# The SSD skip term from TensorE to ScalarE and VectorE, with a chunk load and a state update moved

## The diff under test

- The skip term is no longer a matmul with a diagonal matrix. ScalarE multiplies x by the skip factors in four passes for each unit (`skips`, into `xD`), and `join` on VectorE adds first `xD`, out of PSUM, and then `t1`. PSUM is released to `between` after the first of these (`joined`), where it had been after the only addition (`mixed`).
- The load of HGRN chunk c+1 is issued in tick 2c, ahead of the SSD loads of that tick. It was the load of chunk c+2 behind them; the early load of chunk 2 before the loop is gone.
- The update of the SSD state (`update` on TensorE, `advance` on VectorE) stands at the end of the tick, behind the last level, the normalisation and the HGRN scaling.

```diff
--- before.py
+++ after.py
@@ -1888,7 +1888,7 @@
         E, L = s.sb("E", [P, 4, GT, P]), s.sb("L", [P, 2, SHG, P])
         CB, Btok = s.sb("CB", [P, 2, P]), s.sb("Btok", [P, 2, P])
         xdt, xw = s.sb("xdt", [P, 2, SHG, HP]), s.sb("xw", [P, 2, SHG, HP])
-        t1, direct, o = s.sb("t1", [P, GT, P]), s.sb("direct", [P, SG, GT, P]), s.sb("o", [P, 4, GT, P])
+        t1, xD, o = s.sb("t1", [P, GT, P]), s.sb("xD", [P, 2, GT, P]), s.sb("o", [P, 4, GT, P])
         sq, rs, state = s.sb("sq", [P, 2, GT, P]), s.sb("rs", [P, P]), s.sb("state", [P, SG, SHG, HP])
         A, Bm = s.sb("A", [ROWS, N], F32R), s.sb("Bm", [ROWS, 2, 4, CH], F32R)
         nrow, lrow = s.sb("nrow", [SH, 2, CH]), s.sb("lrow", [SH, 2, CH])
@@ -1915,8 +1915,8 @@
         u_in, e_in, b_in, s_out = s.sems("u_in", 4), s.sems("e_in", 4), s.sems("b_in", 2), s.sems("s_out", 4)
         crossed, turned, spread, expd, moved, widened, xtimed, weighted, etimed = (
             s.sem(n) for n in ("crossed", "turned", "spread", "expd", "moved", "widened", "xtimed", "weighted", "etimed"))
-        intered, scaled, skipped, yed, mixed, gated, squared, added, summed, logged, rooted, normed = (
-            s.sem(n) for n in ("intered", "scaled", "skipped", "yed", "mixed", "gated", "squared", "added", "summed", "logged", "rooted", "normed"))
+        intered, scaled, skipped, yed, joined, mixed, gated, squared, added, summed, logged, rooted, normed = (
+            s.sem(n) for n in ("intered", "scaled", "skipped", "yed", "joined", "mixed", "gated", "squared", "added", "summed", "logged", "rooted", "normed"))
         updated, decayed, stated, pooled = (s.sem(n) for n in ("updated", "decayed", "stated", "pooled"))
         block = s.block()
         TICKS = 2 * C + LAG + 3
@@ -1999,7 +1999,6 @@
                 rowstore(r)
             bload(0)
             eload(0)
-            hload(2)
             uload(1)
             eload(1)
             for r in range(2, 4):
@@ -2010,12 +2009,13 @@
                     if c + 1 < C:
                         bload(c + 1)
                         vload(c + 1)
+                else:
+                    if c + 1 < C:
+                        hload(c + 1)
                 u = unit(T)
                 if u is not None and u + 2 < U:
                     uload(u + 2)
                     eload(u + 2)
-                if T % 2 == 0 and c + 2 < C:
-                    hload(c + 2)
 
         @block.gpsimd
         def _(pool):
@@ -2153,6 +2153,14 @@
                 wait(act, updated, u - 1)
                 nc.scalar.copy(Btok[:, u % 2], psM[:, P:2 * P]).then_inc(moved, 1)
 
+            def skips(u):
+                g = u % 2
+                act.wait_ge(u_in[u % 4], 64 * (u // 4 + 1))
+                wait(act, joined, u - 1)
+                for a in range(GT):
+                    ins = nc.scalar.activation(xD[:, u % 2, a], xs[:, u % 4, a], ACT.Copy, scale=skip[:, g * GT + a:g * GT + a + 1])
+                ins.then_inc(skipped, 1)
+
             def square(u):
                 act.wait_ge(gated, u + 1)
                 wait(act, summed, u - 1)
@@ -2196,10 +2204,6 @@
             act.wait_ge(eye, 2)
             nc.scalar.activation(identR[:], ident[:], ACT.Copy)
             nc.scalar.activation(negR[:], neg[:], ACT.Copy).then_inc(rounded, 1)
-            for g in range(SG):
-                for a in range(GT):
-                    ins = nc.scalar.activation(direct[:, g, a], ident[:], ACT.Copy, scale=skip[:, g * GT + a:g * GT + a + 1])
-            ins.then_inc(skipped, 1)
             act.wait_ge(set_up, 6)
             act.wait_ge(filled, 3)
             for T in range(TICKS + 1):
@@ -2231,6 +2235,8 @@
                     hsquare(tail(T))
                 if T % 2 == 1 and T < 2 * C:
                     keys(T // 2)
+                if u is not None:
+                    skips(u)
                 if back is not None:
                     square(back)
                 ahead(2)
@@ -2305,8 +2311,12 @@
             def join(u):
 
                 dve.wait_ge(yed, u + 1)
+                dve.wait_ge(skipped, u + 1)
                 wait(dve, s_out[u % 4], 16 * (u // 4))
-                tt(o[:, u % 4], psY[:].rearrange("p (a t) -> p a t", a=GT), t1[:], add).then_inc(mixed, 1)
+                y = o[:, u % 4]
+                tt(y, psY[:].rearrange("p (a t) -> p a t", a=GT), xD[:, u % 2], add).then_inc(joined, 1)
+                dve.wait_ge(joined, u + 1)
+                tt(y, y, t1[:], add).then_inc(mixed, 1)
 
             def scale(u):
                 dve.wait_ge(intered, u + 1)
@@ -2393,12 +2403,13 @@
                 hg(2)
                 if u is not None:
                     scale(u)
-                    advance(u)
                 hg(3)
                 if unit(T - 2) is not None:
                     norm(unit(T - 2))
                 if late(T) is not None:
                     hscale(late(T))
+                if u is not None:
+                    advance(u)
 
         @block.tensor
         def _(pe):
@@ -2463,19 +2474,16 @@
                 mm(psB[:], identR[:], bcast(negR[:], 4), start=False, stop=True).then_inc(spread, 1)
 
             def inside(u):
-                pe.wait_ge(scaled, u + 1)
-                pe.wait_ge(skipped, 1)
                 pe.wait_ge(widened, 2 * u + 2)
                 pe.wait_ge(xtimed, u + 1)
+                pe.wait_ge(scaled, u + 1)
                 for h in range(SHG):
-                    rows, at_a = slice(h % 2 * HP, h % 2 * HP + HP), slice(h // 2 * P, (h // 2 + 1) * P)
-                    if h % 2 == 0:
-                        mm(psY[:, at_a], direct[:, u % 2, h // 2], xs[:, u % 4, h // 2], start=True, stop=False)
-                    ins = mm(psY[rows, at_a], xdt[:, u % 2, h], L[:, u % 2, h], start=False, stop=True)
+                    rows = slice(h % 2 * HP, h % 2 * HP + HP)
+                    ins = mm(psY[rows, h // 2 * P:(h // 2 + 1) * P], xdt[:, u % 2, h], L[:, u % 2, h], start=True, stop=True)
                 ins.then_inc(yed, 1)
 
             def between(u):
-                wait(pe, mixed, u)
+                wait(pe, joined, u)
                 wait(pe, stated, u - 1)
                 for a in range(GT):
                     ins = mm(psY[:, a * P:(a + 1) * P], state[:, u % 2, 2 * a:2 * a + 2].rearrange("p h e -> p (h e)"), Ct[:, u % 4], start=True, stop=True)
@@ -2554,9 +2562,10 @@
                     total(unit(T - 2))
                 if u is not None:
                     between(u)
-                    update(u)
                 if lv[3]:
                     level(*lv[3])
+                if u is not None:
+                    update(u)
```

## The program it belongs to

```python
# SSD, per chunk (x is scaled by dt; state carried over chunks)
y = einsum('btsg,btsgj,bsgjp->btgjp', cb, L, xdt)              # within the chunk
y = y + einsum('btgn,bgjpn,btgj->btgjp', C, state, exp(cum))   # from the state
state = state * exp(last) + einsum('bsgn,bsgj,bsgjp->bgjpn', B, exp(last - cum), xdt)
...
yc = (yc + ssd_d[l][:, None] * xs_h) * silu(ssd_z)             # the skip term, then the gate
yc = rmsnorm(yc, ssd_norm_w)
# HGRN, per chunk
scores = einsum('bhtd,bhsd,bhtsd->bhts', q, k, decay)          # decay = exp(differences of cum)
o = einsum('bhts,bhsv->bhtv', scores, v) + einsum('bhtd,bhdv->bhtv', q * exp(cum), state)
```

## The kernel as it stood

| what | value |
|---|---|
| median of 3 runs | 5006.78 us (4995.01 to 5008.3) |
| profiled execution, its own time | 5006.78 us |
| its span in the trace | 5005.1 us |
| stretch 4300 to 4400 us (inside the stage): TensorE busy | 87.68 us |
| the same stretch: VectorE busy | 92.08 us |
| the same stretch: ScalarE busy | 42.56 us |
| the same stretch: GpSimd busy | 72.90 us |
| the same stretch: granted TensorE clock, DMA rate | 0.93, 139 GB/s |
| VectorE's waits from 4200 to 4490 us: on the HGRN output matmuls (L2263 after L2436) | 9.1 us, 10 times |
| the same: on other TensorE work (L2309, L2274, L2315, L2287) | 4.2, 3.5, 1.9 and 1.9 us |

### Its profile

One profiled execution on the slowest core, in us unless ns is written; L12 is line 12 of the kernel. 1 busy time (PEld: TensorE's weight loads), 2 busy tenths in 40 slices (PEclk: granted clock), 3 DMA queues, 4 the chain that ended last, 5 costly groups with the idle time before them and its releaser, 6 DMA issues. The chain is left out here.

```text
span 5005.1 us, 51190 instructions
## 1 busy us (share of the span) xinstructions
PE 4154.9 (83%) x19270; PEld 3269.5 (65%) x19270; DVE 2537.0 (51%) x3272; ACT 1544.0 (31%) x2462; POOL 1131.8 (23%) x911
## 2 busy tenths in 40 slices
PE   7757998677689699868768879999998658886997
PEld 1436886566567588656646768878886437774776
DVE  1444863577633486357754654440000279994554
ACT  1233111556421211155642122241111354443331
POOL 0312110111121111011112111111110037775443
PEclk9968999788899799978889989999998879997998
DMA  7424122311242312231124231132121245445452
GB/s 296 163 81 149 59 80 70 101 47 46 79 175 87 121 59 80 74 96 49 45 81 166 93 131 68 70 114 101 67 75 61 96 131 146 136 128 150 169 175 103
DMA packets 307710, 527.90 MB, mean 105 GB/s; under 512 B 26238, under 2 KB 203030, under 8 KB 288344
## 3 DMA queue, kind: packets, MB, share of 16 engines
q1 hardware_dynamic: 272362, 364.87, 23.2%
q0 software_dynamic: 35136, 160.23, 8.5%
HBM read 372.02 MB, written 153.00 MB: 105 GB/s over the span
## 5 line engine op out<-in xcount | busy, mean ns | idle before, releaser
L457 PE MATMUL in_ps<-h,in_wp 128*128 128x512 f32 x6624 | 1510.5, 390 | 18.6 <-POOL in_wp L620 18.6
L457 PEld LDWEIGHTS in_ps<-h,in_wp 128*128 128x128 f32 x6624 | 1247.9, 188 | 281.1 <-POOL in_wp L620 21.1
L1620 PE MATMUL out_ps<-out_y,out_wp 128*128 128x512 f32 x3072 | 723.4, 397 | 75.5 <-ACT out_y L1514 34.9
L1620 PEld LDWEIGHTS out_ps<-out_y,out_wp 128*128 128x128 f32 x3072 | 586.8, 192 | 211.3 <-issue 65.9
L590 DVE SCALAR_TENSOR_TENSOR cy<-cu,in_cw,cy 128x2048 f32<-128x2048 f32 x120 | 314.5, 2621 | 4.3
L1553 POOL TENSOR_TENSOR out_wp<-out_w,out_wp 128x2048 fp32r<-128x2048 f32 (+1 forms) x48 | 192.9, 4023 | 430.0 <-ACT out_wp L1503 429.9
L518 ACT ACTIVATE in_ob<-in_ps 128x2048 f32<-128x2048 f32 x37 | 69.7, 1885 | 664.4 <-PE in_ps L457 664.4
L981 DVE TENSOR_TENSOR att_pT<-att_T,att_pT 128x512 fp32r<-128x512 f32 x320 | 221.1, 691 | 98.3 <-ACT att_pT L905 98.1
L620 POOL TENSOR_TENSOR in_wp<-in_w,in_wp 128x1024 fp32r<-128x1024 f32 x75 | 201.9, 2693 | 251.7 <-ACT in_wp L468 216.4
L960 DVE CUSTOM_DVE_ANT_0 att_S<-att_S,att_mk,att_nsink 128x640 f32<-128x640 f32 x256 | 226.7, 886 | 41.6 <-PE att_S L829 40.0
L671 DVE TENSOR_TENSOR hi_wp<-hi_w,hi_wp 128x512 fp32r<-128x512 f32 x8 | 4.9, 684 | 461.2 <-ACT hi_wp L691 461.2
(11 more groups left out here) (481 smaller groups left out, 6716.8 us busy)
## 6 DMA issues: line engine op xcount, KB each, us to landing
in_w<-in_w_in SPq DMA_DIRECT2D x75, 512.0 KB, 3.7
ada_w<-in_w_ada SPq DMA_DIRECT2D x18, 2048.0 KB, 9.7
gates<-in_ob POOLq DMA_DIRECT2D x36, 1024.0 KB, 4.2
out_w<-in_w_out SPq DMA_DIRECT2D x32, 1024.0 KB, 4.8
att_qf<-q SPq DMA_DIRECT2D x64, 256.0 KB, 4.3
out_yr<-y SPq DMA_DIRECT2D x16, 1024.0 KB, 7.9
x<-out_x POOLq DMA_DIRECT2D x64, 256.0 KB, 2.6
out_yr<-y SPq DMA_DIRECT2D x32, 512.0 KB, 5.7
```

What stands on the lines that cost most here:

```text
L457: mm = nc.tensor.matmul(ps[:, q, c * W:(c + 1) * W], wp[:, q, i, k], h[:, j, k, c * W:(c + 1) * W], start=(n + k == 0), stop=(n == 2 and k ...
L1620: mm = nc.tensor.matmul(ps[:, u % NB, :W], wp[:, u % NW, a, k], y[:, c % 2, b, k], start=(i + k == 0), stop=(i == 2 and k == KY - 1))
```

## Forecast, written ahead of the run

The prediction took VectorE to set the mixing stage's pace, busy 92.08 of 100 us. It summed 91 us for the moved load and 8 for the skip term to 99 us slower: 5105 us, range 5060 to 5145.

## Timing with the edit

Run time went up by 2.5%.

| | before | after |
|---|---|---|
| median | 5005.73 us (4 runs) | 5126.9 us (4 runs, 5117.74 to 5135.55) |
| profiled execution: its own time | 5006.78 us | 5131.58 us |
| its span | 5005.1 us | 5129.9 us |
| first difference of chunk 0 to that of chunk 15 | 4053.6 to 4485.6, 432.0 us | 4057.6 to 4614.0, 556.4 us |

The ratio is 1.0246 (95% interval 1.0222 to 1.027): 121 us slower. The last row holds all of it: the loop over the chunks grew by 124.4 us and the whole span by 124.8.

A forecast was written before the change was run, and what follows sets the result against it.

The forecast's parts named there:

- three terms of the sum: Mixing stage: skip term with second addition, 8 us slower; later state update, no figure given; moved HGRN load, 91 us slower.
- The stall: VectorE's wait for the moved HGRN load at the first difference: 5.5 to 8 us, central 6.5, for 14 chunks, 91 us.
- The issues: On the sync queue, issuing the four HGRN blocks after the E rows was to take 2 to 5 us.
- The second addition: On VectorE for each unit: 1.9 us a chunk, net some 0.5 after shrinking waits, 8 us in 16 chunks.
- The stand-in for the addition: The nearest addition-like pass over 128x512 in SBUF, 933 ns, used to price the second addition on VectorE.
- The prediction's own case for the other side: HGRN blocks land within 5 us, TensorE's relief removes VectorE's other waits: about 4998 us; faster 0.05, same 0.06.
- The relief of TensorE: The skip term takes four pairs of matmuls per unit from TensorE, 313 ns each, some 2.4 us a tick.
- mostly trades places: The state update placed later in the tick was to change its position mostly without effect; no size was given.

## Afterwards

### Why the prediction was right, and where its terms were off

**The cause is the load of the HGRN chunk, issued in the tick that uses it.** The prediction said that the sync queue, held at the row load until the odd tick's exponents, would issue the chunk's four blocks too late for VectorE's first difference. So it was. With only this load moved, the kernel before went to 5107.72 us (ratio 1.0234); with only this load put back, the changed kernel came to 5001.99 us (ratio 1.0026) against 5126.9 us (ratio 1.0246). In the trace after the change VectorE waits 147.0 us for the chunk loads in the stage, and the loop over the chunks is 124.4 us longer of 124.8 us in all.

**The time, 5126.9 us, lies in the range 5060 to 5145, but all three terms of the sum missed, two of them against each other, and that these two cancelled is luck.** In parts, each on top of the one before: the skip term 20 us faster (4971.67 against 4991.78), the later state update 30 us slower (5001.99 against 4971.67), the load 110 us slower (1.0246 less 1.0026, of 4991.78; moved by itself it cost 116). The prediction had +8, 0 and +91. The state update was not moved by itself, nor beside the moved load alone.

- *The stall was put at 6.5 us a chunk and charged in full.* It measured 9.8 (147.0 us in 15 waits, 88.4 us in the 9 from 4250 to 4580 us). The prediction had the last block land 15.5 to 18 us after the row load (18.5 by its own terms, a stall of 8.7 at the top where it wrote 8); it landed 20 us after. The issues were put at 2 to 5 us, and the last began 3.2 us after the first; but it landed 11.8 us after its own start, where the median of the kernel before, 8.4, had been taken. It stood behind 1.4 MB that had been issued since the row load (v and gate 512 KB, one SSD unit 640 KB, its two E loads 256 KB). Put at the head of the burst, the same blocks landed in 3.7 us in the median, where they took 9.9, the stall was gone past the start of the loop, and the time was 5007.33 us (ratio 1.0025). So the wait is made of the burst ahead in the queue as much as of the late release. Nor is the wait the price: with the load moved alone 162.8 us of waiting cost 116, with VectorE's other waits and passes shorter beside it. The term came out near the mark because the stall was put too short and its price too high.
- *The second addition was to cost VectorE more than it won back, 8 us in all.* By itself the skip term's edit won 20 us. The stand-in for the addition was a row of 933 ns, the mean of 10 passes of 0.67 to 0.68 us and 9 of 1.22 to 1.23; the addition took 709. VectorE's waits on TensorE, the one for the HGRN output too, fell from 20.6 to 1.0 us in a stretch of 290, where the prediction kept that one and let the others shrink at best; it added these others up to 13.5 us, and the table gives 11.5. The prediction's own case for the other side, that TensorE's relief ends VectorE's waits, was right in this half; its other half, four blocks landing within 5 us, was not. And the new additions, two of 709 ns a chunk, lengthened VectorE's busy time by only 0.4: busy 92.08 of 100 us in chunks of 30.56 is 28.1 us a chunk, 98.77 in chunks of 28.85 is 28.5. One reason is in the trace: the differences on VectorE took 1033 ns before and 791 ns with the skip term moved, though they do the same. (The relief of TensorE was put at 2.4 us a tick; the row of the skip term's matmuls has 33.7 us busy in 19 units, 1.8 a tick. Neither entered the sum.)
- *The later state update "mostly trades places".* It does not. TensorE transposes the next unit's x into the PSUM bank that the state update reads last, and with the update at the end of the tick it waited 54.0 us for that in 19 units, with the skip term and the update moved and the load in its old place; VectorE then waited for ScalarE's root (20.7 us) and for TensorE's levels (10.8 us), and was busy 89.10 of 100 us instead of 98.77. In the kernel with all three edits TensorE waited there 28.4 us in 16 units (4250 to 4580 us); how much of the 30 us is left beside the load's stall is not shown.

The Trainium skill, "DMA: Bandwidth & Descriptors", section "Rules for kernel authors", says to issue a transfer early, compute, and wait on its semaphore late, so that the fixed cost overlaps. The trace agrees: in the kernel before, the load that the first difference at 4332.83 uses was issued 27.6 us ahead,

```profile
4305.19 1.35 SPq L1948 DMA_DIRECT2D mix_cum<-hcum  x1
```

and past the start of the loop that difference waited at most 1.4 us, and for other work; issued 4.4 us before VectorE was ready for it (4323.77 against 4328.15), it made VectorE wait 10.61 us, and some 9 to 11 us in the other chunks past the start.

### What to carry to other kernels

A load's place in a queue's program is not its time: look for the wait that holds the queue ahead of it and count the bytes issued between that wait and the load, then hold the landing against the moment of use. When an edit has several parts, look for each one's own wait and time each part by itself; here a part worth 20 us and one that cost 30 were hidden behind one of 110. A mean over passes of two lengths (0.67 and 1.22 us, mean 933 ns) prices neither. A wait is not a price: 162.8 us of it cost 116 us of time with the load moved alone. An operation that moves late in a tick keeps the next holder of its buffer waiting: 2.8 us a unit here, for some 30 us of time in all.

### What the hardware showed that had not been expected

VectorE's passes over SBUF do not have one duration. With the load put back, the same line took, without GpSimd's multiplication and beside it:

```profile
4309.39 0.41 DVE L2273 TENSOR_TENSOR mix_X<-mix_cum 128x256 f32<-128x256 f32 x1
...
4313.14 1.26 POOL L2052 TENSOR_TENSOR mix_L<-mix_L,mix_CB 128x512 f32<-128x512 f32 x1
4313.24 1.44 DVE L2273 TENSOR_TENSOR mix_X<-mix_cum 128x256 f32<-128x256 f32 x1
```

The first found GpSimd without arithmetic and took 0.41 us; the second began 0.10 us after GpSimd's pass and ended 0.28 us after it, 1.44 us long. It holds through the stage: of the 96 passes on this line and the next (4200 to 4490 us), 57 took 0.39 to 0.42 us, and the 39 longer ones, 0.94 to 1.50 us, all ended 0.27 to 0.29 us after a pass of GpSimd. A pass of VectorE that reads PSUM and SBUF kept its duration beside GpSimd, as all 19 on its line did (0.67 to 0.69 us):

```profile
4302.84 1.46 POOL L2052 TENSOR_TENSOR mix_L<-mix_L,mix_CB 128x512 f32<-128x512 f32 x1
...
4303.08 0.68 DVE L2325 TENSOR_TENSOR mix_t<-mix_psY,mix_E 128x512 f32<-128x512 f32 x1
```

So busy time on VectorE holds time in which GpSimd was at work, and a share of 92% did not mean that two added passes must lengthen the chunk. The Trainium skill, "SBUF — State Buffer", section "SBUF: two separate sides", says that VectorE, in a pass with two SBUF inputs, and GpSimd share a port pair as an exclusive lock, and that the later one waits in full; these rows agree. No run here took GpSimd's work away, so that fewer meetings with it made the differences 242 ns shorter is argued and not shown.

The same queue landed the chunk's four 256 KB blocks in 2.7 to 5.6 us at the head of a burst and in 7.4 to 12.4 us behind 1.4 MB of it.
